# Projections of q, k and the gate z in one alternating order, spread over the whole scan

## The chip, the cores and the metric

One Trainium2 chip, all 8 cores. Every core runs the same program on its own data: 2 of the 16 prompt sequences (2048 tokens each) and 16 of the 128 sample sequences (8 tokens each). No core waits for another. The metric is the device time of the slowest core in microseconds (us). Before the change it is 3865.23 us, the median of three runs from 3862.40 to 3871.82.

## The reference

One decoder layer with two branches on the same normalised input. Cut to what matters here:

```python
h = rms_norm(x, norm_w)
q, k, v, z_a, z_s, xbc, dt_raw, g = split(h @ w_in)
# branch A: sliding-window attention
q = partial_rope(rms_norm(q), pos); k = partial_rope(rms_norm(k), pos)
o_a = window_attention(q, k, v, sinks)              # window 128, exp and a sum
# branch B: Mamba-2 scan, chunks of 128
xbc = silu(causal_conv(xbc)); xs, B, C = split(xbc)
dt = softplus(dt_raw + dt_bias); a_cs = cumsum(dt * A)
y = (C B^T * exp(segment sums of a)) (dt xs) + exp(a_cs) * (C @ state) + D_skip * xs
state = state * exp(a_cs[-1]) + B^T (decay * dt * xs)
y = grouped_rms_norm(y * silu(z_s)) * ssd_norm_w
p_a = (o_a * silu(z_a)) @ w_attn_proj ;  p_s = y @ w_ssd_proj
out = x + (sigmoid(g_a) * p_a + sigmoid(g_s) * p_s) @ w_out
```

What matters below is which nonlinear function each projection needs. The gate z, in its two parts z_a and z_s, goes through silu. The norms of q and k need a logarithm and an exponential. The scan's decays and the attention's scores need an exponential.

## The kernel before

The 4096 prompt tokens of a core go in 16 tiles of 256 tokens (t = 0 to 15, two chunks of 128 each). The sample tokens are a 17th tile, t = 16, which has its own order and is not touched here. `all_steps` writes one list of steps, a step being a tuple such as `('qk', t, ci)`. Five functions, one for each engine queue, walk this same list and emit what their engine has to do for each step. The list therefore fixes the order on TensorE, VectorE, ScalarE, GpSimd and SyncE alike, and a step that waits on an engine holds up everything behind it there.

A prompt tile has three stages in the list.

1. The 24 `xbc` projections with the causal convolution, mixed with the output projections of the tile before.
2. The z stage: 8 `zs` steps (one chunk and 512 columns each, 8 matmuls of 512 columns, silu on ScalarE, line 909) and 8 `za` steps (8 matmuls of 256 columns, silu, line 971). Among them stand the first four turns of the scan.
3. Everything else: `qk_turns` (10 projections of q and k, then v), the attention, the gates g, and the norms of the next tile, all spread among the other turns of the scan.

The steps that the prediction speaks of are these:

- `qk` is a projection on TensorE, line 560. `qev` copies its result and squares it on ScalarE (lines 951 and 952) and multiplies it by the cosine on VectorE (line 1232), which is what frees the PSUM bank. `qfin` forms for two `ci` the sum of squares and the rotated part (TensorE 639, 643), takes a logarithm and an exponential (ScalarE 959, 963) and finishes on VectorE (1238, 1244, 1250).
- The scan works by units of one chunk and one of 4 groups. `cb` is the product of C and B, `seg` forms the segment sums (TensorE 714 to 717), of which ScalarE takes the exponential (line 1029, tile `Eb`). `ebc` multiplies both on VectorE (1304), `y` needs that product (TensorE 727 to 738, VectorE 1325, 1330, 1338). `st` updates the state, `ysq` and `sb` are a square and a copy on ScalarE (1036, 1040).
- `sc` are the attention's scores, whose exponential is line 987. `gate` and `gtanh` are the gates g at the tile's end (1060 and 1068).

PSUM is a ring of 8 banks: each result takes the next bank in the order of the list, whatever it is. TensorE waits in `open_bank` until the result of eight places earlier has been released by the engine that reads it.

Weights come in groups of 1 MB (bfloat16, 512 columns) into four SBUF buffers, a ring as well, in the order of first use (`wpos`). `load_weights` on GpSimd's queue issues the next load as soon as the group four places earlier has been used for the last time, and these issues are in order. In tile 0 the weights come from the float32 originals and are written back as bfloat16 once.

ScalarE holds one table of functions at a time. The program has no line for it. A table load stands in the trace as ACT_TABLE_LOAD under the line of the activation that needed it.

Of the kernel before, what the change touches and what calls it, by code (L numbers as in the profile page):

```python
# [40 lines left out]
NCH = NT // 128  # L41
# [4 lines left out]
def is_last(t):  # L46
    return t < SMP and t % (SEQ // NT) == SEQ // NT - 1


def is_first(t):  # L50
    return t < SMP and t % (SEQ // NT) == 0


def spread(a, b):

    out, j = [], 0
    for i, turn in enumerate(a):
        out += turn
        while j < len(b) and j * len(a) < (i + 1) * len(b):
            out += b[j]  # L60
            j += 1
    for turn in b[j:]:
        out += turn
    return out


def spread_turns(a, b):

    out, j = [], 0
    for i, turn in enumerate(a):  # L70
        out.append(turn)
        while j < len(b) and j * len(a) < (i + 1) * len(b):
            out.append(b[j])
            j += 1
    return out + b[j:]


def chunks(t):
    return 1 if t == SMP else NCH


def rms_turns(t):
    return [[(k, t, c)] for c in range(chunks(t)) for k in ('rms', 'rmsT')]


def dt_turns(t):
    return [[(k, t, c)] for k in ('dt', 'dtl', 'prep') for c in range(chunks(t))]


def xbc_turns(t):  # L90
    turns = []
    for ci in range(24):
        turns.append([('xbc', t, ci)] + ([('csilu', t, ci - 2)] if ci >= 2 else []))
        if ci % 4 == 3 and (t == SMP or is_last(t)):
            turns[-1].append(('cvout', t, ci // 4))
    turns[-1] += [('csilu', t, 22), ('csilu', t, 23)]
    return turns


def z_turns(t):  # L100
    return [[('zs', t, g, c)] for g in range(4) for c in range(chunks(t))] + [[('za', t, ci)] for ci in range(8)]


def ssd_turns(t):

    units = [(t, c, g) for c in range(chunks(t)) for g in range(4)]
    turns = [[('rows', t, 0), ('xt', t, 0, 0)], [('xt', t, 0, 1)], [('btok', t, 0), ('dxe', t, 0, 0)], [('cb',) + units[0], ('dxe', t, 0, 1)]]
    turns += [[('seg',) + units[0], ('cb',) + units[1]], [('seg',) + units[1]], [('ebc',) + units[0]]]
    for u, x in enumerate(units):
        c, g = x[1:]  # L110
        more = c + 1 < chunks(t)
        turns.append([('y',) + x])
        turns.append(([('ebc',) + units[u + 1]] if u + 1 < len(units) else []) + ([('cb',) + units[u + 2]] if u + 2 < len(units) else []))
        if g == 0 and more:
            turns.append([('rows', t, c + 1)])
        turns.append([('seg',) + units[u + 2]] if u + 2 < len(units) else [])
        turns.append([('st',) + x] if t != SMP else [])
        turns.append([('ysq',) + x] + ([('sb',) + units[u - 1]] if u and t != SMP else []))
        if g == 1 and more:
            turns += [[('xt', t, c + 1, 0)], [('dxe', t, c + 1, 0)]]  # L120
        if g == 3:
            if t == SMP:
                turns.append([('sstate', t, 0)])
            elif not more:
                turns.append([('sb',) + x])
            turns.append([('yn', t, c)] + ([('xt', t, c + 1, 1)] if more else []))
            if more:
                turns += [[('btok', t, c + 1), ('dxe', t, c + 1, 1)]]
            turns += [[('yT', t, c, i)] for i in range(4)]
    return turns  # L130


def qk_turns(t):
    turns = []
    for ci in range(10):
        turns.append([('qk', t, ci)] + ([('qev', t, ci - 1)] if ci % 2 else []))
        if ci % 2:
            turns.append([('qev', t, ci)])
        elif ci:
            turns.append([('qfin', t, ci // 2 - 1)])  # L140
    turns += [[('v', t, c)] for c in range(chunks(t))]
    turns.append([('qfin', t, 4)])
    if t == SMP or is_last(t):
        turns[-1] += [('vout', t, 0), ('kout', t, 0)]
    return turns


def attn_turns(t):

    if t == SMP:  # L150
        return [[('asmp', t, b)] for b in range(NB)]
    turns, late = [], []
    for j in range(2):
        for c in range(2):
            for n, (e, kt) in enumerate((e, kt) for e in range(2) for kt in range(2)):
                turns.append([('sc', t, c, j, e, kt)] if not (is_first(t) and c == 0 and kt == 0) else [])
                if n and late:
                    turns[-1] += late.pop(0)
            late = [[('ad', t, c, j), ('an', t, c, j)], [('atn', t, c, j)]]
    return turns + [[]] + late  # L160


def gate_turns(t):
    return [[('gate', t, ci)] for ci in range(16)]


def tail_turns(t):
    turns = [[('pa', t, co)] for co in range(8)]
    turns += [[('ps', t, co)] for co in range(8)]
    return turns + [[('wo', t, g, c)] for g in range(2) for c in range(chunks(t))]  # L170


def all_steps():
    out = [x for turn in rms_turns(0) + dt_turns(0) for x in turn]
    for t in range(NPT + 1):
        if t == SMP:
            out.append(('scin', t, 0))
        x = xbc_turns(t)
        out += [y for turn in x[:4] for y in turn]
        out += spread(x[4:], tail_turns(t - 1) if t else [])  # L180
        if t != SMP:
            scan = ssd_turns(t)
            out += spread(z_turns(t), scan[:4])
            gates = gate_turns(t)
            norms = spread_turns(rms_turns(t + 1), gates[0:4])
            f = qk_turns(t) + spread_turns(attn_turns(t), norms + gates[4:8]) + spread_turns(dt_turns(t + 1), gates[8:16])
            out += spread(f, scan[4:])
            out.append(('gtanh', t, 0))
            if is_last(t):
                out.append(('sout', t, 0))  # L190
        else:
            gates = gate_turns(t) + [[('gtanh', t, 0)]]
            turns = z_turns(t) + [[('spre', t, g)] for g in range(4)] + qk_turns(t) + attn_turns(t) + ssd_turns(t) + gates + tail_turns(t)
            out += [y for turn in turns for y in turn]
    return out
# [73 lines left out]
def build_program():  # L269
# [36 lines left out]
    with es:  # L306
# [95 lines left out]
        unit = [u.bitcast(F32).rearrange("p (c n) -> p c n", c=8) for u in units]  # L402

        steps = all_steps()
        slot = {}
        for s in steps:
# [1404 lines left out]
```

## Time and profile before

| | before |
|---|---|
| median of 3 runs | 3865.23 us |
| profiled execution | 3856.06 us |
| its slowest core, span | 3854.9 us |
| cores | 3809.2 to 3854.9 us |
| TensorE busy | 2713.4 us (70%) |
| VectorE busy | 2176.8 us (56%) |
| ScalarE busy | 1631.3 us (42%) |
| mean granted TensorE clock | 0.856 |

The profile is of one execution and one core, the slowest. Busy time is the time in which an engine has an instruction under way. Every window and start below is counted from the first instruction of that core.

### The profile page before, as it was taken

The page shows a single profiled execution, that of the slowest core. Times are in us where ns is not written, and L with a number is a line of the kernel's source. Part 1 is how long each engine was busy: PE and PEld are TensorE (multiplying, and loading weights), DVE is VectorE, ACT ScalarE, POOL GpSimd, SP SyncE. Part 2 cuts the span into 40 slices and gives each one's busy share as a digit, 9 for nine tenths or more (in the row PEclk, how much of TensorE's full clock was granted, in tenths as well). Part 3 has the DMA queues.
Part 4 walks back from the last instruction along what each step waited for, and adds up shares of the span by engine and source line. Part 5 has one row for each costly group of instructions (what it writes and reads, how often), then busy time and mean ns, then how long its engine had stood idle before and what let it go on. Part 6 is the DMA issues. An engine that isn't in the chain of part 4 may idle for free.

```text
span 3854.9 us, 67271 instructions; the slowest of 8 cores (3809.2 to 3854.9 us)
## 1 busy us (share of the span) xinstructions
PE 2713.4 (70%) x20061; PEld 1818.1 (47%) x20274; DVE 2176.8 (56%) x4895; ACT 1631.3 (42%) x4025; POOL 349.7 (9%) x624
## 2 busy tenths in 40 slices
PE   3575787877787778878777778787878787664313
PEld 2243454545455555545454545454546464341213
DVE  5173474747474747474656666565756574430444
ACT  3251444545453536353535353545454544421200
POOL 1000000000000000001010001000000000114200
PEclk8787898989898989988898899898989898785556
DMA  7777435353535352626262535353534444379556
GB/s 163 168 179 190 178 138 194 136 190 133 190 130 196 120 201 102 219 72 238 106 217 103 205 127 198 134 192 140 192 136 170 144 152 174 80 232 159 104 174 208
DMA packets 205238, 624.90 MB, mean 162 GB/s; under 512 B 45796, under 2 KB 124772, under 8 KB 142600
## 3 DMA queue, kind: packets, MB, share of 16 engines
q0 software_dynamic: 104832, 520.93, 42.5%
q1 hardware_dynamic: 100056, 99.64, 8.2%
q8 instruction: 178, 2.92, 0.3%
q14 instruction: 172, 1.41, 0.1%
HBM read 593.20 MB, written 71.44 MB: 172 GB/s over the span
## 4 chain that ended last, share of the span: by engine, by line
PE 38%; DMA 29%; issue 12%; DVE 11%; ACT 7%; POOL 1%; DVEq 1%; SPq 0%; ACTq 0%; POOLq 0%
PE bank L560 15%; DMA wbuf<-wbf 13%; DMA wbf<-wbuf 7%; PE bank L779 4%; DMA sss<-gT 3%; PE bank L789 3%; PE bank L616 2%; DVE acc L1222 2%; PE bank L675 1%; PE bank L664 1%; DMA wbuf<-wall 1%; DMA sss<-qT 1%; PE bank L715 1%; ACT Eb L1029 1%; PE bank L717 1%
## 5 line engine op out<-in xcount | busy, mean ns | idle before, releaser
L560 PE MATMUL bank<-hT,wbuf 128*128 128x256 bf16 (+2 forms) x7888 | 1074.6, 289 | 212.2 <-DVE t L1232 102.1
L560 PEld LDWEIGHTS bank<-hT,wbuf 128*128 128x128 bf16 x7888 | 779.7, 104 | 436.3 <-issue 286.3
L1222 DVE SCALAR_TENSOR_TENSOR acc<-bank,prm_sb,acc 128x256 f32<-128x256 f32 x1152 | 548.3, 482 | 228.0 <-ACT acc L919 141.3
L1460 POOL DMA_DIRECT2D wbuf<-wbf x432 | 229.0, 530 | 3127.9 <-PE bank L560 2388.2
L919 ACT ACTIVATE acc<-bank,prm_sb 128x256 f32<-128x256 f32 x384 | 175.8, 466 | 491.5 <-PE bank L560 491.4
L779 PE MATMUL bank<-ynT,wbuf 128*128 128x256 bf16 (+1 forms) x2176 | 276.3, 285 | 80.4 <-DMA wbuf<-wbf 64.1
L616 PE MATMUL bank<-wbuf,hT 128*128 128x512 bf16 x1036 | 267.8, 412 | 90.1 <-DMA wbuf<-wbf 58.3
L935 ACT ACTIVATE xbcT<-acc,prm_sb 128x256 bf16<-128x256 f32 (+1 forms) x408 | 201.2, 497 | 181.7 <-DVE acc L1222 181.1
L779 PEld LDWEIGHTS bank<-ynT,wbuf 128*128 128x128 bf16 x2176 | 216.4, 103 | 125.6 <-issue 89.4
L1232 DVE SCALAR_TENSOR_TENSOR t<-bank,prm_sb,rope_sb 128x256 f32<-128x256 f32 x160 | 75.5, 479 | 340.6 <-ACT qsq L952 340.5
L1060 ACT ACTIVATE gT<-bank 128x256 bf16<-128x256 f32 (+1 forms) x272 | 99.4, 372 | 340.1 <-DMA sss<-gT 192.9
L616 PEld LDWEIGHTS bank<-wbuf,hT 128*128 128x128 bf16 x1056 | 106.6, 104 | 234.3 <-issue 142.1
L789 PE MATMUL bank<-wbuf,qT 128*128 128x512 bf16 x498 | 144.9, 435 | 77.1 <-DMA wbuf<-wbf 66.0
L909 ACT ACTIVATE zs<-bank 128x512 bf16<-128x512 f32 x132 | 78.8, 597 | 239.2 <-PE bank L616 239.2
L1295 DVE TENSOR_TENSOR dxe<-xtok,dte 128x1024 bf16<-128x1024 bf16 x66 | 80.3, 1218 | 167.1 <-ACT xtok L1011 167.1
L987 ACT ACTIVATE Pt<-bank 128x512 bf16<-128x512 f32 x248 | 147.9, 597 | 59.9 <-PE bank L656 59.5
L560 PE MATMUL bank<-zaT,wbuf 128*128 128x256 bf16 (+1 forms) x1088 | 142.2, 277 | 40.6 <-DVE acc L1222 25.6
L1029 ACT ACTIVATE Eb<-bank 128x512 bf16<-128x512 f32 x264 | 149.2, 603 | 26.8 <-PE bank L717 24.6
L656 PE MATMUL bank<-qT,kT 64*128 64x512 bf16 x248 | 98.9, 408 | 69.2 <-DVE kT L1255 30.2
L848 PE MATMUL bank<-Pt,dxe 128*128 128x128 bf16 x256 | 29.8, 309 | 149.1 <-DVE Pt L1424 149.1
L560 PEld LDWEIGHTS bank<-zaT,wbuf 128*128 128x128 bf16 x1088 | 104.6, 101 | 63.5 <-issue 48.7
L756 PE MATMUL bank<-cb_sb,yb 128*128 128x128 bf16 x528 | 60.7, 255 | 103.9 <-DVE yb L1356 81.4
(213 smaller groups left out, 4598.9 us busy)
## 6 DMA issues: line engine op xcount, KB each, us to landing
wbuf<-wbf POOLq DMA_DIRECT2D x432, 1024.0 KB, 7.1
xin<-xp SPq DMA_DIRECT2D x64, 512.0 KB, 11.9
wbuf<-wall POOLq DMA_DIRECT2D x27, 1024.0 KB, 10.3
wbf<-wbuf POOLq DMA_DIRECT2D x27, 1024.0 KB, 12.2
yp<-sttr SPq DMA_DIRECT2D x64, 256.0 KB
gT<-sssm SPq DMA_DIRECT2D x22, 512.0 KB, 4.5
sss<-gT SPq DMA_DIRECT2D x22, 512.0 KB, 5.5
qT<-sssm SPq DMA_DIRECT2D x10, 512.0 KB, 4.6
```

The lines of the kernel that those rows point to most:

```text
L560: i = T.matmul(bk[:, 0:n], lhsT=wbuf[ws][:, kc, cj * 128:(cj + 1) * 128], rhs=src[:, kc, 0:n], start=(kc == 0), stop=(kc == 7))
L616: i = T.matmul(bk[:, 0:512], lhsT=hT[t % 2][:, kc, c * 128:(c + 1) * 128], rhs=wbuf[ws][:, kc, :], start=(kc == 0), stop=(kc == 7))
L656: T.matmul(bk[:, 0:512], lhsT=kT[half, j, ko:ko + 128], rhs=qT[half, 4 * j:4 * j + 4, c * 128:(c + 1) * 128], start=True, stop=True).then_ ...
L779: i = T.matmul(bk[:, 0:n], lhsT=wps[ws][:, kc, co % 2 * 128:(co % 2 + 1) * 128], rhs=ynT[:, kc, 0:n], start=(kc == 0), stop=(kc == 15))
L789: i = T.matmul(bk[:, 0:512], lhsT=mT[:, kc, c * 128:(c + 1) * 128], rhs=wbuf[ws][:, kc, :], start=(kc == 0), stop=(kc == 7))
L919: A.activation(out=acc[j4][:, 0:n], in_=bk[:, 0:n], func=AF.Copy, scale=w0).then_inc(s_tap0, 1)
L935: A.activation(out=xbcT[:, ci, 0:n], in_=acc[ci % 4][:, 0:n], func=AF.Silu, bias=prm[:, P_CB + ci:P_CB + ci + 1], scale=1.0).then_inc(s_si ...
L987: A.activation(out=Pt[x % 8][:], in_=bk[:, 0:512], func=AF.Exp, scale=0.125).then_inc(free[b], 1)
L1029: A.activation(out=Eb[g % 2][:, h * 4:h * 4 + 4, :], in_=bk[:, 0:512].rearrange("p (h l) -> p h l", h=4), func=AF.Exp).then_inc(free[b], 1)
L1060: A.activation(out=gT[:, ci, 0:n], in_=bk[:, 0:n], func=AF.Copy).then_inc(free[b], 1)
L1222: V.scalar_tensor_tensor(out=a, in0=src, scalar=w, in1=a, op0=ALU.mult, op1=ALU.add).then_inc(s_taps, 1)
L1460: G.dma_start(out=wbuf[w][:], in_=wbf[g] if t else wall[g]).then_inc(ld_w[w], 16)
```

## The change

`all_steps` no longer puts the z stage ahead of the rest. A new function `zq_turns` makes one list out of both. For each pair of q or k projections it sets a `qk`, its `qev` and one z step, then the next `qk`, its `qev` and one z step. `qfin` of the pair before stands right behind the first `qk`. After five pairs (10 `qk`, 8 `zs`, 2 `za`) come the two `v` steps, the last `qfin`, and the six `za` that are left. The whole list is spread over all turns of the scan rather than over those from the fifth on. The number of steps is the same, 4101.

```diff
+def zq_turns(t):
+
+    z = [x for turn in z_turns(t) for x in turn]
+    turns = []
+    for m in range(5):
+        turns += [[('qk', t, 2 * m)] + ([('qfin', t, m - 1)] if m else []), [('qev', t, 2 * m), z.pop(0)]]
+        turns += [[('qk', t, 2 * m + 1)], [('qev', t, 2 * m + 1), z.pop(0)]]
+    turns += [[('v', t, c)] for c in range(NCH)] + [[('qfin', t, 4)]]
+    if is_last(t):
+        turns[-1] += [('vout', t, 0), ('kout', t, 0)]
+    return turns + [[x] for x in z]
...
             scan = ssd_turns(t)
-            out += spread(z_turns(t), scan[:4])
             gates = gate_turns(t)
             norms = spread_turns(rms_turns(t + 1), gates[0:4])
-            f = qk_turns(t) + spread_turns(attn_turns(t), norms + gates[4:8]) + spread_turns(dt_turns(t + 1), gates[8:16])
-            out += spread(f, scan[4:])
+            f = zq_turns(t) + spread_turns(attn_turns(t), norms + gates[4:8]) + spread_turns(dt_turns(t + 1), gates[8:16])
+            out += spread(f, scan)
```

ScalarE's queue, tile t = 11, from the first silu of the z stage. Before the change (`zs` and `zaT` are the silu results, `Eb` the scan's exponential, `rsq` logarithm and exponential of the norm, `qraw` and `qsq` the copies of q):

```order
L909 ACTIVATE zs<-bank 128x512 x4
L1011 ACTIVATE xtok<-bank 128x1024
L909 ACTIVATE zs<-bank 128x512 x3
L971 ACTIVATE zaT<-bank 128x256
L1023 ACTIVATE Btok<-bank 128x512
L971 ACTIVATE zaT<-bank 128x256 x4
L1018 ACTIVATE cbm<-bank 128x128
L971 ACTIVATE zaT<-bank 128x256 x3
L1029 ACTIVATE Eb<-bank 128x512 x2
```

The changed program has every line number higher by 12 or 13. Its queue in the same tile, from the second silu:

```order
L921 ACTIVATE zs<-bank 128x512
L1030 ACTIVATE cbm<-bank 128x128
L971 ACTIVATE rsq<-bank 128x256 x2
L975 ACTIVATE rsq<-rsq 128x256 x2
L1041 ACTIVATE Eb<-bank 128x512 x2
L1030 ACTIVATE cbm<-bank 128x128
L963 ACTIVATE qraw<-bank 128x256
L964 ACTIVATE qsq<-bank 128x256
L921 ACTIVATE zs<-bank 128x512
L1041 ACTIVATE Eb<-bank 128x512 x2
L963 ACTIVATE qraw<-bank 128x256
L964 ACTIVATE qsq<-bank 128x256
```

The sixteen silu stood in one block, ahead of the first exponential. Now silu (921) and exponential or logarithm (971, 975, 1041) follow each other by turns.

TensorE's queue, tile t = 11, at the start of the same stretch. Before:

```order
L616 MATMUL bank<-wbuf,hT 128x512 x8
L683 MATMUL bank<-cb_sb,PA 128x128
L684 MATMUL bank<-cb_sb,PU 128x128
L692 MATMUL bank<-cb_sb,xbcT 128x128 x8
L616 MATMUL bank<-wbuf,hT 128x512 x32
L692 MATMUL bank<-cb_sb,xbcT 128x128 x8
L616 MATMUL bank<-wbuf,hT 128x512 x24
L560 MATMUL bank<-hT,wbuf 128x256 x8
```

And now, in the changed program, where 628 is the old 616 and 572 the old 560:

```order
L572 MATMUL bank<-hT,wbuf 128x256 x8
L695 MATMUL bank<-cb_sb,PA 128x128
L696 MATMUL bank<-cb_sb,PU 128x128
L704 MATMUL bank<-cb_sb,xbcT 128x128 x8
L628 MATMUL bank<-wbuf,hT 128x512 x8
L704 MATMUL bank<-cb_sb,xbcT 128x128 x8
L572 MATMUL bank<-hT,wbuf 128x256 x8
L712 MATMUL bank<-cb_sb,xbcT 128x128 x4
L628 MATMUL bank<-wbuf,hT 128x512 x8
L718 MATMUL bank<-xbcT 128x128
L572 MATMUL bank<-hT,wbuf 128x256 x8
L651 MATMUL bank<-qsq,cb_sb 128x256 x2
```

The first projection is now one of q (a `qk`), and the second is the first of z, which takes its weights from the second group of the stretch rather than from the first.

## Rows read from the trace of the kernel before

**Rows 1.** The page, part 1: busy time of the engines; part 4: the chain.

```profile
PE 2713.4 (70%) x20061; PEld 1818.1 (47%) x20274; DVE 2176.8 (56%) x4895; ACT 1631.3 (42%) x4025; POOL 349.7 (9%) x624
...
PE 38%; DMA 29%; issue 12%; DVE 11%; ACT 7%; POOL 1%; DVEq 1%; SPq 0%; ACTq 0%; POOLq 0%
```

**Rows 2.** Windows: tile 11's z stage, q-k stage, rest; tile 12's first two; tile 0's.

```profile
core 4: us, PE busy (x) PEld busy (x) DVE busy (x) ACT busy (x) POOL busy (x), PEclk, DMA share, GB/s
...
2397.70:2424.80 27.10, 23.85 (x159) 14.31 (x160) 4.94 (x6) 11.14 (x22) 3.70 (x8) 1.00 0.99 351
2424.80:2468.90 44.10, 29.12 (x205) 19.08 (x206) 28.49 (x61) 23.47 (x66) 1.76 (x4) 0.84 0.29 103
2468.90:2530.50 61.60, 49.03 (x394) 31.47 (x399) 47.70 (x115) 37.39 (x95) 2.12 (x4) 0.92 0.22 76
2591.80:2663.40 71.60, 54.01 (x363) 33.99 (x366) 33.36 (x67) 34.62 (x88) 5.39 (x11) 0.88 0.56 195
87.20:213.40 126.20, 68.85 (x388) 40.42 (x393) 33.67 (x67) 37.16 (x94) 10.59 (x20) 0.76 0.68 157
```

**Rows 3.** Table loads of the whole span, groups by line on ScalarE.

```profile
L1068 ACT ACT_TABLE_LOAD x17 | 21.8, 1283 | 7.0 <-ACT gT L1060 6.6 <-DVE ynT L1361 0.4
L1029 ACT ACT_TABLE_LOAD x16 | 20.5, 1283 | 26.8 <-PE bank L717 26.8
```

**Rows 4.** Timeline of ScalarE around three table loads: start us, us, instruction.

```profile
43.34 0.47 ACT L919 ACTIVATE acc<-bank,prm_sb 128x256 f32<-128x256 f32 x1 [0.42 <-PE bank L560]
43.94 1.28 ACT L935 ACT_TABLE_LOAD   x1
45.23 0.51 ACT L935 ACTIVATE xbcT<-acc,prm_sb 128x256 bf16<-128x256 f32 x1
...
2425.53 1.28 ACT L1029 ACT_TABLE_LOAD   x1 [1.22 <-PE bank L717]
2426.83 1.09 ACT L1029 ACTIVATE Eb<-bank 128x512 bf16<-128x512 f32 x2
...
2529.24 1.28 ACT L1068 ACT_TABLE_LOAD   x1 [0.41 <-ACT gT L1060]
```

**Rows 5.** Timelines of tile 11: GpSimd's issue of two loads; TensorE's start of the z stage.

```profile
2396.78 1.07 POOL L1460 DMA_DIRECT2D wbuf<-wbf  x2 [13.92 <-PE bank L560]
...
2397.74 1.89 PE L616 MATMUL bank<-wbuf,hT 128*128 128x512 bf16 x8
...
2403.57 5.58 PE L616 MATMUL bank<-wbuf,hT 128*128 128x512 bf16 x23 [1.65 <-DMA wbuf<-wbf]
```

**Rows 6.** Timelines of tile 11's q-k stage: VectorE from 2431, TensorE from 2436.

```profile
2431.35 0.68 DVE L1325 TENSOR_TENSOR yt<-bank,ea 128x512 f32<-128x512 f32 x1
2433.00 0.69 DVE L1338 TENSOR_TENSOR yb<-yt,zs 128x512 bf16<-128x512 f32 x1 [0.17 <-ACT rsq L959]
2434.94 0.75 DVE L1250 TENSOR_TENSOR qT<-t,rsq 128x256 bf16<-128x256 f32 x2
2436.22 0.47 DVE L1232 SCALAR_TENSOR_TENSOR t<-bank,prm_sb,rope_sb 128x256 f32<-128x256 f32 x1
...
2436.84 1.87 PE L560 MATMUL bank<-hT,wbuf 128*128 128x256 bf16 x8 [4.13 <-DVE t L1232]
2458.51 0.66 PE L692 MATMUL bank<-cb_sb,xbcT 128*128 128x128 bf16 x8
2459.01 1.04 PE L560 MATMUL bank<-hT,wbuf 128*128 128x256 bf16 x8
```

**Rows 7.** ScalarE's groups in 2397.7 to 2468.9 us, tile 11: busy, mean ns, idle before.

```profile
L909 ACT ACTIVATE zs<-bank 128x512 bf16<-128x512 f32 x8 | 4.8, 597 | 10.1 <-PE bank L616 10.1
L951 ACT ACTIVATE qraw<-bank 128x256 bf16<-128x256 f32 x10 | 4.0, 398 | 2.2 <-PE bank L560 2.2
L1018 ACT ACTIVATE cbm<-bank 128x128 bf16<-128x128 f32 x5 | 1.4, 278 | 4.0 <-PE bank L706 4.0
L1036 ACT ACTIVATE zs<-yb 128x512 bf16<-128x512 bf16 x2 | 1.3, 639 | 0.0
L1040 ACT ACTIVATE Sb<-S 128x512 bf16<-128x512 f32 x1 | 0.6, 628 | 0.0
```

## The prediction

> **What bounds the kernel now.** I read the page first. No engine is full over the span: TensorE is busy for 70%, VectorE 56%, ScalarE 42%, and the chain that ended last is mixed, with 38% on TensorE, 29% on transfers and 12% issue [rows 1]. The share of ScalarE looks like room to spare, which is why I went on by stage. Tile 11 stands for the fifteen tiles 1 to 15. Its z stage lasts 27.1 us. TensorE is busy for 23.85 of them at the full granted clock (1.00), VectorE for only 4.94, and the DMA engines for a share of 0.99: the stage streams weights as fast as they come. The q-k stage behind it, up to the first exponential of the scores, lasts 44.1 us, and there nothing is full: TensorE 29.12, VectorE 28.49, ScalarE 23.47, DMA 0.29, granted clock 0.84 [rows 2]. What bounds it is the chain from engine to engine. Rows 6 show its worst link. After the `y` step VectorE works through three operations of `y` and six of `qfin`, from 2431.35 on, and only then frees the bank of a q projection at 2436.22; TensorE has stood for 4.13 us, and its next eight matmuls take 1.87 us where eight in a run take 1.04 (2459.01), so it resumes at the lower level of its clock, 1.2 in place of 2.4 GHz [rows 6].
>
> So the idea of the change finds real ground: 71.2 us for the two stages (71.6 in tile 12), of which TensorE could do the work in some 42. That estimate is 8 `zs` at 8 x 0.216 = 1.73 us (23 matmuls in 5.58 us, less the last one's tail) [rows 5], 8 `za` at 0.87 us, 20.8 in all, and 21 for the q-k stage without its idle time and at the full clock. I take 72 us as the mean of the stretch from the first z matmul to the first exponential of the scores.
>
> **The change, part by part.**
>
> *Work.* The matmuls, vector operations and activations are the same ones. The third stage from the scores on keeps its order, except that one `ysq` and one `sb` now stand ahead of the first `sc` and no longer behind it. That is 0.64 + 0.63 us of ScalarE [rows 7], 1.25 with the overlap, which the stretch takes over from the stage behind it.
>
> *Table loads.* This is what the diff does not show. Silu and tanh share a table, and logarithm and exponential another: before, there are two loads in each tile, one at the first `Eb` (x16) and one at `gtanh` (x17), 1.283 us each [rows 3]. Going through the new list and counting every change between the two kinds, I get 18 in a tile instead of 2, of which 17 fall in the stretch up to the scores instead of 1, and 290 in the program instead of 36. That is 254 more, 254 x 1.283 = 326 us of ScalarE. In the stretch it is 16 x 1.283 = 20.5 us per tile. A load starts only when the activation's input is there: the one at 2425.53 comes behind a wait of 1.22 us for TensorE's L717 [rows 4]. It cannot hide in the idle time ahead of it.
>
> What a load costs beside its own length I take from the one that interrupts a run of work: the activation at 43.34 ends at 43.81, the load starts at 43.94, and the next activation starts at 45.23, 0.01 us behind the load's end [rows 4]. So it is 0.14 us of gap, and the usual overlap of two activations is lost. I take 1.43 us for one, 16 x 1.43 = 22.9 us. The other end is the load at `gtanh`, behind 0.41 us of idle [rows 4]; 1.70 us for one, which would make 27.2.
>
> The Trainium skill, ScalarE: Activation LUTs, section What ACT_TABLE_LOAD costs, gives the load as about 1283 ns, which the trace confirms, and adds a drain of about 1380 ns to each. By that rule the sixteen would cost 42.6 us; the 0.13 us between an activation's end and a load at 43.94 speaks against it [rows 4].
>
> *ScalarE's floor.* In the 71.2 us it is busy for 11.14 + 23.47 = 34.6 us (34.62 in tile 12) [rows 2]. With 22.9 and 1.25 it is 58.8 us. TensorE's 42 and VectorE's 33.4 lie below. The stretch that nothing bounded now has ScalarE as its floor, at 58.8 against the 72 of today. If ScalarE never waited, a tile would win 72 + 1.25 - 58.8 = 14.5 us.
>
> *ScalarE's waits.* It does wait, so I went through the new order by hand with the durations of the rows. Four places stand out.
>
> (a) The start. The first z step now uses the second weight group of the stretch. Both loads were issued at 2396.78, and the second landed at 2403.57, when TensorE had used up the first one for 8 + 8 matmuls and then waited 1.65 us. That is 5.8 us after the stage's start at 2397.74 [rows 5]. In the new order TensorE has 1.4 us of work (`qk`, two transposes for `rows`, eight for `xt`) before it needs this group. It waits 4.4 us instead of 1.65, then starts at the lower clock, 3.4 us for the first `zs`. ScalarE loses about 6 us here.
>
> (b) The third z step takes the bank of the third q projection, eight places back, and stands right behind that projection's `qev` on ScalarE. ScalarE finishes the copies, VectorE needs 0.48 us to free the bank, TensorE 1.73 to 3.4 us for the `zs`: about 4 us of idle ScalarE, and then the table load.
>
> (c) The `cb` of the third unit takes the bank of the fifth q projection. VectorE frees that behind `qfin` and the first `y`, as in rows 6. Here TensorE stands some 3 us and resumes slowly, and ScalarE goes hungry over `cb`, `qev`, `zs` and `seg`: about 5 us.
>
> (d) One half of the fourth `seg` takes the bank of the ninth projection: 1 to 2 us with what hangs on it.
>
> Together 16 us, so the stretch takes 58.8 + 16 = 75 us. Against 72 + 1.25 that is 2 us longer per tile, in fifteen tiles 30 us.
>
> For the bounds of the waits I take 5 us, if VectorE keeps ahead, which leaves (a) alone, and the low price of (b) to (d) at zero; and 26 us, between my 16 and the 36.6 us for which ScalarE is idle in the stretch today (71.2 - 34.6). The first gives 63.8 us, 9.4 less a tile, 141 us in all. The second gives 85 us, 11.6 more a tile, 174 us in all.
>
> *Tile 0.* Its stretch lasts 126.2 us, with TensorE busy for 68.85 [rows 2]. It fetches float32 weights and writes them back; nine groups make 14 us each, in any order. ScalarE's 37.2 us and 24 more fit beside them. I take 0, from -10 to +5.
>
> *The other engines and queues.* The nine weight groups are now fetched over the whole stretch instead of six of them at a share of 0.99. The waits of the z stage for weights other than (a) go, and TensorE's gain from that is in the walk above. SyncE's input loads keep their place relative to the norms. The last tile does not change.
>
> **Sum.** 30 us on the profiled execution's 3856, 3886. The runs' median stands 9 us above that execution, so 3895 us.
>
> **The rivals.**
>
> *The cover works (faster).* VectorE gets its q work from the first moment, where it now idles through the z stage (4.94 of 27.1 us) [rows 2]. Each z step gives TensorE 1.7 us of work between links of the chain, so an `Eb` is ready before `y` asks for it. If (b) to (d) shrink to half or less, the stretch falls to 64 to 70 us and the kernel to about 3865 - 90 = 3775 us. It decides below 73 us of stretch. Against it: ScalarE is at 58.8 then, and every bank it holds is held longer.
>
> *The chains stack (much slower).* The place is the bank ring. ScalarE at 80% load releases late, TensorE stands for 3 or 4 us more often and spends more time at 1.2 GHz, where its 42 us of work weigh up to 84. With 10 us more a tile than I take, it is 3895 + 150 = 4045 us. For it: the granted clock of 0.84 in the q-k stage [rows 2]. It decides from a wait of 20 us.
>
> *A switch costs more than a load.* If each has the 0.41 us of the `gtanh` load, 254 x 0.27 = 69 us come on top, 3964 us. Beside it stands the drain of the page named above, 254 x 1.38 = 351 us and some 4245 us if nothing absorbs it, by the page's figure.
>
> *The loads do not appear*, because both kinds are served by one table or the loads are placed elsewhere. Then the floor is 36 us, TensorE's 42 rules, and with the waits the stretch is near 56 us: 17 a tile, 3610 us. The sixteen loads at L1029 speak against it [rows 3].
>
> **How the numbers follow.** Forecast 0.45, cover works 0.30, chains stack 0.17, dearer switch 0.05, no loads 0.03. A measurement of this kernel can tell about 0.3%, 12 us, from no change. Of the forecast's cases 0.08 lie within that, of the cover's 0.04. So faster 0.29, same 0.12, slower 0.59. The range that should hold the time 8 times in 10 goes from 3800 to 4010. It takes in half of the cover's cases and the milder half of the stacking chains. The likeliest case's own range is 3870 to 3970.
>
> **What would show it.** ACT_TABLE_LOAD x290, 1283 ns each, and ScalarE busy for about 1631 + 326 = 1957 us. From the first `qk` of tile 11 to the first exponential of its scores about 75 us, ScalarE busy for 56 to 58 of them; a wait for wbuf<-wbf of about 4.4 us ahead of the first `zs`; ScalarE's waits named PE L628 and L718. The stage behind it within 2 us of 61.6 [rows 2]. The forecast is wrong if the stretch is below 72 us, if ScalarE's waits in it are below 10 us or above 22, or if what stands behind it moves by more than 3 us a tile.

## The result, and the profile after

The changed kernel takes 3974.28 us (median of 4 runs, 3966.64 to 3988.86), where the kernel before takes 3866.34 beside it. It is slower by the ratio 1.0285, with a 95% interval from 1.0254 to 1.0316. Times are medians of all runs of a kernel, while the ratios compare only executions without the lower granted clock that comes over half of the chip in some of them and makes those a few per cent longer. The forecast had the direction and 30 us; the change costs 108.

The page of the changed kernel, its span, busy times and chain by engine:

```profile
span 3966.1 us, 67510 instructions; the slowest of 8 cores (3931.5 to 3966.1 us)
...
PE 2734.9 (69%) x20045; PEld 1829.3 (46%) x20274; DVE 2189.2 (55%) x4895; ACT 1947.3 (49%) x4279; POOL 350.4 (9%) x624
...
PE 37%; DMA 26%; ACT 13%; issue 12%; DVE 9%; POOL 1%; another core or an unknown queue 1%; DVEq 0%; ACTq 0%; SPq 0%; POOLq 0%
```

ScalarE has 254 instructions more and 316 us more of busy time, and its share of the chain went from 7% to 13% [rows 1]. The 254 are table loads. Their groups on ScalarE, by the line of the activation that needed them (columns: busy us, mean ns, idle before and its releaser):

```profile
L971 ACT ACT_TABLE_LOAD x65 | 83.4, 1283 | 38.4 <-PE bank L651 37.8
L921 ACT ACT_TABLE_LOAD x64 | 82.1, 1283 | 97.2 <-PE bank L628 96.5
L1041 ACT ACT_TABLE_LOAD x63 | 80.8, 1283 | 1.9 <-PE bank L729 0.5
L983 ACT ACT_TABLE_LOAD x63 | 80.8, 1283 | 17.9 <-PE bank L572 16.8
L1080 ACT ACT_TABLE_LOAD x17 | 21.8, 1283 | 7.0 <-ACT gT L1072 6.5 <-DVE ynT L1373 0.4
L999 ACT ACT_TABLE_LOAD x14 | 18.0, 1283 | 0.2
```

With the four single ones that are not shown they are 290, where rows 3 and three single ones made 36. So much was forecast. What the whole span doesn't tell is where the time went. For that I took from both timelines, for each prompt tile, the start of the stretch (its first projection of q or z), the first exponential of the scores, and the tanh of the gates at the tile's end. Means over tiles 1 to 15, in us:

| | convolution stage | stretch to the scores | behind the scores | tile |
|---|---|---|---|---|
| before | 68.8 | 72.5 | 63.3 | 204.6 |
| changed | 70.2 | 73.7 | 68.7 | 212.6 |

The merged stretch is only 1.2 us longer. The stage behind it, in which no projection was merged, is 5.4 us longer.

Both rows are of the slowest core, which is core 4 before and core 2 in the changed kernel, and the cores of one execution differ by up to 2 us in such a mean. Taken over all eight cores of the same two executions, the three stages last 69.2, 71.4 and 63.3 us before and 69.6, 73.5 and 68.2 us in the changed kernel. So the convolution stage grows by 0.3 us, the stretch by 2.0 and the stage behind the scores by 4.9, in fifteen tiles 5, 31 and 74 us.

The windows of tile 11 in the changed kernel answer to the second to fourth of rows 2 (busy us of each engine, granted clock, DMA share, GB/s):

```profile
core 2: us, PE busy (x) PEld busy (x) DVE busy (x) ACT busy (x) POOL busy (x), PEclk, DMA share, GB/s
2477.70:2550.00 72.30, 56.40 (x393) 34.79 (x398) 34.51 (x68) 55.08 (x107) 5.40 (x11) 0.93 0.56 199
2550.00:2618.90 68.90, 48.68 (x363) 31.26 (x367) 47.93 (x114) 36.30 (x94) 2.12 (x4) 0.85 0.18 64
```

In the stretch ScalarE is busy for 55.08 of 72.3 us, where it was busy for 34.6 of 71.2. Behind the scores no engine has over 0.3 us more work than before, all wait more, and the granted clock is 0.85 and no longer 0.92.

Inside the stretch the timelines show the places that had been walked through. TensorE (start us, us, instruction, idle before it and its releaser):

```profile
2483.35 3.54 PE L628 MATMUL bank<-wbuf,hT 128*128 128x512 bf16 x8 [3.39 <-DMA wbuf<-wbf]
...
2496.39 3.03 PE L628 MATMUL bank<-wbuf,hT 128*128 128x512 bf16 x8 [3.51 <-DVE t L1244]
...
2509.75 2.74 PE L628 MATMUL bank<-wbuf,hT 128*128 128x512 bf16 x8 [3.59 <-DMA wbuf<-wbf]
```

ScalarE, the same moments:

```profile
2486.99 0.60 ACT L921 ACTIVATE zs<-bank 128x512 bf16<-128x512 f32 x1 [5.30 <-PE bank L628]
...
2499.51 1.28 ACT L921 ACT_TABLE_LOAD   x1 [3.92 <-PE bank L628]
2500.80 0.60 ACT L921 ACTIVATE zs<-bank 128x512 bf16<-128x512 f32 x1
2501.42 1.28 ACT L1041 ACT_TABLE_LOAD   x1
2502.71 1.09 ACT L1041 ACTIVATE Eb<-bank 128x512 bf16<-128x512 f32 x2
...
2512.57 1.28 ACT L921 ACT_TABLE_LOAD   x1 [3.18 <-PE bank L628]
```

The first z step waits for the second weight group, the third for the bank of the third q projection, and the fifth for its weights. Each time TensorE starts again at the lower level of its clock: eight matmuls of 512 columns take 3.54, 3.03 and 2.74 us where 1.89 is usual [rows 5]. ScalarE waits 5.30, 3.92 and 3.18 us. The first of its silu needs no load; at the other two the load begins only behind the wait.

### The profile page after: what moved, and what is told of

Its sections match the earlier page's. It is cut to its first block, busy times and chain, and to the rows that moved or that the text cites. A ratio compares the mean times of both kernels' runs of the same rounds, so it can differ in the third digit from the quotient of the medians.

```text
span 3966.1 us, 67510 instructions; the slowest of 8 cores (3931.5 to 3966.1 us)
## 1 busy us (share of the span) xinstructions
PE 2734.9 (69%) x20045; PEld 1829.3 (46%) x20274; DVE 2189.2 (55%) x4895; ACT 1947.3 (49%) x4279; POOL 350.4 (9%) x624
## 3 DMA queue, kind: packets, MB, share of 16 engines
q14 instruction: 174, 1.43, 0.1%
## 4 chain that ended last, share of the span: by engine, by line
PE 37%; DMA 26%; ACT 13%; issue 12%; DVE 9%; POOL 1%; another core or an unknown queue 1%; DVEq 0%; ACTq 0%; SPq 0%; POOLq 0%
PE bank L572 13%; DMA wbuf<-wbf 12%; DMA wbf<-wbuf 7%; PE bank L628 5%; PE bank L791 5%; DMA sss<-gT 3%; PE bank L801 2%; DVE acc L1234 2%; PE bank L676 2%; ACT Eb L1041 2%; PE bank L687 2%; DMA sss<-qT 1%; DMA wbuf<-wall 1%; DVE Rr L1282 1%; ACT Rr L1010 1%
## 5 line engine op out<-in xcount | busy, mean ns | idle before, releaser
L628 PE MATMUL bank<-wbuf,hT 128*128 128x512 bf16 x994 | 286.3, 438 | 186.5 <-DMA wbuf<-wbf 98.5
L791 PEld LDWEIGHTS bank<-ynT,wbuf 128*128 128x128 bf16 x2176 | 216.9, 103 | 133.5 <-issue 96.5
L628 PEld LDWEIGHTS bank<-wbuf,hT 128*128 128x128 bf16 x1056 | 107.5, 107 | 319.3 <-issue 246.9
L801 PE MATMUL bank<-wbuf,qT 128*128 128x512 bf16 x498 | 142.9, 431 | 85.5 <-DMA wbuf<-wbf 72.7
L1273 DVE TENSOR_TENSOR Pt<-Pt,cb_sb 128x512 bf16<-128x512 bf16 x248 | 103.5, 422 | 148.7 <-ACT Pt L999 148.5
L921 ACT ACTIVATE zs<-bank 128x512 bf16<-128x512 f32 x132 | 79.0, 599 | 131.3 <-PE bank L628 130.6
L921 ACT ACT_TABLE_LOAD x64 | 82.1, 1283 | 97.2 <-PE bank L628 96.5
```

The lines of the kernel that those rows point to most:

```text
L628: i = T.matmul(bk[:, 0:512], lhsT=hT[t % 2][:, kc, c * 128:(c + 1) * 128], rhs=wbuf[ws][:, kc, :], start=(kc == 0), stop=(kc == 7))
L791: i = T.matmul(bk[:, 0:n], lhsT=wps[ws][:, kc, co % 2 * 128:(co % 2 + 1) * 128], rhs=ynT[:, kc, 0:n], start=(kc == 0), stop=(kc == 15))
L801: i = T.matmul(bk[:, 0:512], lhsT=mT[:, kc, c * 128:(c + 1) * 128], rhs=wbuf[ws][:, kc, :], start=(kc == 0), stop=(kc == 7))
L921: A.activation(out=zs[:, c, g * 512:(g + 1) * 512], in_=bk[:, 0:512], func=AF.Silu).then_inc(free[b], 1)
L1273: V.tensor_tensor(out=P, in0=P, in1=cb[:, C_M4 + kt * 128:C_M4 + (kt + 1) * 128].unsqueeze(1).to_broadcast([128, 4, 128]), op=ALU.mult).th ...
```

## The experiments

The theory after the result has two causes: table loads that eat what merging wins in the stretch, and a third stage whose order I had taken for unchanged. Spreading over all of the scan's turns, and not from the fifth on, shifts scan steps against the steps of attention and gates up to the tile's end. The rival for the second cause is that the merged stretch hands over TensorE and VectorE in a worse state, whatever order follows.

The means of each trace, over tiles 1 to 15 like those above, for its slowest core and in brackets over its eight cores, with the ratio of its times to the kernel before. The bracketed ones compare better from kernel to kernel, since the slowest core is not always the same one.

| kernel | stretch | behind the scores | ratio (95% interval) |
|---|---|---|---|
| before | 72.5 (71.4) | 63.3 (63.3) | 1 |
| changed | 73.7 (73.5) | 68.7 (68.2) | 1.0285 (1.0254 to 1.0316) |
| e1: changed, z activations copy | 65.4 (66.3) | 68.4 (68.4) | 0.9948 (0.9919 to 0.9978) |
| e2: changed, third stage of before | 73.3 (72.7) | 64.4 (64.3) | 1.0078 (1.0055 to 1.0101) |
| e3: first two stages of before, third of changed | 72.3 (71.5) | 67.4 (67.4) | 1.0169 (1.0139 to 1.0198) |
| e4: e1 and e2 together | 63.9 (64.3) | 63.2 (63.4) | 0.9715 (0.9693 to 0.9737) |
| e5, second time: third stage mixed | 74.2 (73.8) | 64.5 (64.4) | 1.0123 (1.0052 to 1.0195) |
| e6: z steps in batches | 69.2 (69.2) | 65.2 (65.1) | 0.9939 (0.9900 to 0.9979) |
| e7: before, with loads added | 78.8 (78.1) | 63.0 (63.0) | 1.0221 (1.0192 to 1.0251) |
| e8: changed, one step moved | 72.7 (73.2) | 68.0 (68.3) | 1.0238 (1.0190 to 1.0287) |
| e9: e6, second group later | 68.2 (68.2) | 64.8 (64.5) | 0.9897 (0.9869 to 0.9925) |

The diffs below are cut to the lines that matter. In them `first_score` gives the place of the tile's first `sc` in a list of steps, and `qk_turns`, `z_turns` and `spread` are functions of the kernel before.

**e1: no silu for z.**

```diff
-A.activation(out=zs[...], in_=bk[:, 0:512], func=AF.Silu).then_inc(free[b], 1)
+A.activation(out=zs[...], in_=bk[:, 0:512], func=AF.Copy).then_inc(free[b], 1)
...
-A.activation(out=zaT[:, ci, 0:n], in_=bk[:, 0:n], func=AF.Silu).then_inc(free[b], 1)
+A.activation(out=zaT[:, ci, 0:n], in_=bk[:, 0:n], func=AF.Copy).then_inc(free[b], 1)
```

> The changed kernel with its order untouched, but the 16 activations of the gate z (zs and za) of each tile copy and no longer take silu. This leaves out the silu of z, so the result is another; the activations have the same sizes, and the 16 extra table loads of a stretch have no reason left. Theory 1 (the loads fill ScalarE and use up what the merging wins in the stretch): 36 loads in all; the stretch from the first q projection to the first exponential of the scores falls from 73.7 us to about 60 (TensorE 42 us of work, and the waits for weights and banks), the stage behind it stays near 68.7; the kernel 3974 - 16 x 13.5 = 3760 us. Rival (the loads mostly lie beside waits that are there anyway): the stretch stays above 69, the kernel above 3900 us.

Measured: 3835.81 us, against 3858.96 for the kernel before in the same session. The loads are back to two in a tile, and a copy takes as long as a silu did (597 ns for a `zs`). The stretch fell by 8.3 us to 65.4 (by 7.1 over the eight cores), not by 13.5 to 60, and what is behind it stayed at 68.4; the traced execution took 3860.62 us, 25 above the median. The loads do cost the stretch its gain, but 7 to 8 us of it and not 13: of 22.9 us of ScalarE that sixteen loads take, the rest lay beside waits.

**e2: the third stage in the order of before.**

```diff
+            rest = spread_turns(attn_turns(t), norms + gates[4:8]) + spread_turns(dt_turns(t + 1), gates[8:16])
+            old = spread(qk_turns(t) + rest, scan[4:])
+            new = spread(zq_turns(t) + rest, scan)
+            late = set(old[first_score(old):])
+            out += [x for x in new if x not in late] + old[first_score(old):]
```

> The merged stretch of the changed kernel up to the first scores, and from there on the order of the kernel before, step for step (one ysq and one sb go back behind the first sc). Theory 1 (the third stage got 5.4 us longer because the scan's turns stand otherwise among its steps): the stage behind the first scores goes back from 68.7 to about 63.3 us with the stretch at 72.5, the kernel to 3974 - 15 x 6.6 = 3875 us, within 15 us of before. Rival (it is longer because the merged stretch leaves TensorE and VectorE without the lead that they had, whatever the order behind): that stage stays at 67 to 69 and the kernel at 3950 to 3975 us.

Measured: 3884.98 us, 10 us from what was expected. Behind the scores it takes 64.4 us with the very same order of steps in front (73.3). So the state that the stretch leaves is not what costs; some 1 us of the 5.4 is left to it.

**e3: the other half.** The same splice the other way round, with the first two stages of before and the third of the changed kernel.

```diff
+            old = spread(z_turns(t), scan[:4]) + spread(qk_turns(t) + rest, scan[4:])
+            new = spread(zq_turns(t) + rest, scan)
+            late = set(new[first_score(new):])
+            out += [x for x in old if x not in late] + new[first_score(new):]
```

> The other half: z stage and q-k stage of the kernel before, in its order, and from the first scores on the order of the changed kernel. 36 table loads. Theory 1 (order of the third stage): the stage behind the first scores takes about 68.7 us, the stretch 72.5 and one ysq and one sb, 1.3 more; the kernel 3866 + 15 x 6.5 = 3960 us. Rival (state left by the merged stretch): the stage stays at 62 to 63 us, the kernel at 3866 to 3875 us.

Measured: ratio 1.0169, slower than before by some 65 us, without a single merged step and with 36 loads. Behind the scores it takes 67.4 us. The shift of the third stage alone, which was not the purpose of the change, makes the kernel slower.

**e4: both edits.**

> Both edits at once: merged stretch with copies in place of the silu of z (which is left out), and behind the first scores the order of before. It shows what the merging is worth alone. If the two causes add up: stretch about 60, stage behind it about 63.3, the kernel 3866 - 16 x 12.5 = 3666 us. If the merged stretch costs the stage behind it something in any case, that stage stays above 66 and the kernel above 3710 us.

Measured: 3747.63 us. The causes add up. In ratios to the kernel before, the copy takes 3.4% off the changed kernel (1.0285 to 0.9948) and 3.6% off e2 (1.0078 to 0.9715), and the old third stage takes 2.1% off the changed kernel and 2.3% off e1. Each of these differences is known to some 0.3 or 0.4%. 2.1% of 3866 us are 80 us. But the level is 3748 and not 3666: without any extra load the merged stretch still takes 63.9 us, in which nothing is full. Tile 11 of this kernel, stretch and what is behind it:

```profile
2309.80:2372.70 62.90, 50.34 (x368) 32.12 (x366) 34.41 (x68) 34.80 (x89) 4.91 (x10) 0.95 0.55 206
2372.70:2435.50 62.80, 49.68 (x399) 31.20 (x399) 47.55 (x115) 37.40 (x96) 2.64 (x5) 0.92 0.28 93
```

ScalarE is busy for 34.8 of 62.9 us, as before, and behind the scores the clock is 0.92 again. Merging alone is worth 8.6 us a tile on the slowest cores (72.5 - 63.9) and 7.1 over the eight (71.4 - 64.3).

**e5: where in the third stage.** Changed order up to the fourth `yT` of the first chunk, the order of before from there.

```diff
+            late = old[old.index(('yT', t, 0, 3)) + 1:]
+            early = [x for x in new if x not in set(late)]
+            out += early + late
```

> The changed kernel up to the fourth transpose of y of the first chunk (yT), some 22 us behind the first scores, and the order of before from there to the tile's end. The timelines of tile 11 keep step in both orders for those 22 us (tenth exponential of the scores at 20.4 us before and 20.9 in the changed kernel, counted from the first) and part by 6.5 us behind it (37.6 against 44.1). Theory (the loss lies in the second half, where the third y of VectorE now stands ahead of two masks of the scores that TensorE waits for): the stage takes about 64.5 us instead of 68.7 and the kernel about 3895 us. Rival (the first half delays what only shows later, by the norm's start at 3.4 instead of 1.2 us): the stage stays above 67, the kernel above 3940.

Of the six runs of this kernel only the fastest, 3884.17 us, can be compared with the kernel before (the others took 3961.92 to 4033.63 us). It is some 0.7% above it, but one run gives no interval, so the kernel was run again:

> The same kernel as e5_half, since no comparison of that one came about: the changed kernel up to the fourth yT of the first chunk, the order of before behind it. Tiles 2 to 5 of its first trace, at the full share of the clock, had 63.8 to 64.6 us behind the first scores. Theory (the loss lies in the second half): that holds in all tiles, the kernel at about 3895 us. Rival (it shows later, through the norm's late start): above 67 us and 3940.

Measured: 64.5 us behind the scores, as with the whole stage of before (64.4), ratio 1.0123. The interval is wide (1.0052 to 1.0195), and takes in both the single run of the first time and e2, but the stage's length is plain. The loss lies in the second half, from about 22 us behind the first scores on. The one `ysq` and one `sb` that moved ahead of the scores stay there in this kernel, so they are not the cause.

**e8: one step.** The first `y` of the second chunk back behind the next `sc`.

```diff
+            part = spread(f, scan)
+            first = min(part.index(('sc', t, 0, 1, 0, kt)) for kt in range(2) if ('sc', t, 0, 1, 0, kt) in part)
+            y = part.index(('y', t, 1, 0))
+            if y < first:
+                part[y:first + 1] = part[y + 1:first + 1] + [part[y]]
+            out += part
```

> The changed kernel with one step per tile moved: y of chunk 1, group 0, goes behind the next sc, as it stood before. If the loss in the third stage comes from this step (its three vector operations ahead of the mask of the scores), the stage falls from 68.7 to about 65 us and the kernel to about 3920 us. Rival (the loss comes from the order of the whole second half, in several places): the stage stays above 67.5 us and the kernel above 3950 us.

Measured: 68.0 us behind the scores (68.3 over the eight cores, where the changed kernel has 68.2), ratio 1.0238, whose interval overlaps that of the changed kernel. So this step alone doesn't carry the loss. The waits of the stage show several places. Selected lines of the changed kernel, 2550 to 2618.9 us (engine and line, who it waited for, us in total, times, longest):

```profile
DVE Pt L1273 <- ACT Pt L999: 10.1, 6, 4.3
ACT hT L878 <- DVE sm L1154: 5.2, 2, 2.8
ACT cbm L1030 <- DVE Eb L1316: 4.2, 1, 4.2
...
PE bank L768 <- DVE yb L1368: 4.4, 1, 4.4
PE bank L744 <- DVE zaT L1285: 3.9, 2, 2.3
PE bank L589 <- DVE xn L1159: 3.2, 1, 3.2
PE bank L676 <- DVE Pt L1273: 2.8, 1, 2.8
```

And of the kernel before, 2468.9 to 2530.5 us, where every line number is lower by 12:

```profile
ACT cbm L1018 <- PE bank L706: 3.8, 1, 3.8
ACT hT L866 <- DVE sm L1142: 3.1, 2, 2.5
DVE Pt L1261 <- ACT Pt L987: 2.5, 2, 1.6
...
PE bank L756 <- DVE yb L1356: 4.2, 1, 4.2
PE bank L656 <- DVE ynT L1361: 2.2, 1, 2.2
PE bank L560 <- DVE zaT L1273: 1.6, 1, 1.6
PE bank L664 <- DVE Pt L1261: 1.0, 1, 1.0
```

VectorE's mask of the scores waits for ScalarE 10.1 us instead of 2.5, and TensorE stands for VectorE for 17.8 us in all, where it was 11.5. Which of the shifted steps does it is left open; that it is several is what e8 leaves as the likeliest, and it was not shown step by step.

**e7: loads where there is room.** The kernel before, in whose z stage every second activation takes the exponential, which makes the gate another function there.

```diff
-func=AF.Silu).then_inc(free[b], 1)
+func=AF.Exp if c and t != SMP else AF.Silu).then_inc(free[b], 1)
...
-func=AF.Silu).then_inc(free[b], 1)
+func=AF.Exp if ci % 2 and t != SMP else AF.Silu).then_inc(free[b], 1)
```

> The kernel before in its own order, but every second activation of the gate z in the prompt tiles takes the exponential and not silu (so the gate is another function there). It adds 14 table loads to the z stage of each tile, 260 in all, where ScalarE is idle for 16 of 27 us. Theory 1 (a load costs 1.43 us of ScalarE and the stage stretches by what exceeds its room): ScalarE needs 11.1 + 20 = 31 us in a stage of 27, so 4 to 6 us a tile, the kernel 3866 + 80 = 3945 us. Rival (a load costs its full price wherever it stands, since it starts only when its input is there): 14 x 1.43 = 20 us a tile, 4185 us. Rival of the other sign (loads vanish in the idle time of a stage that streams weights): within 10 us of before.

Measured: 3945.78 us, where 3945 was expected. The kernel's time agrees better than its step: the stretch grew by 6.3 us a tile (6.7 over the eight cores), where 4 to 6 were expected. Its load groups, 240 in the z steps:

```profile
L971 ACT ACT_TABLE_LOAD x128 | 164.2, 1283 | 15.7 <-PE bank L560 13.5
L909 ACT ACT_TABLE_LOAD x112 | 143.7, 1283 | 97.3 <-PE bank L616 95.7
```

Fourteen loads of 1.28 us are 18 us. What shows of them is about the part that ScalarE had no room for: in tile 11 it is idle for 3.2 us ahead of its second load at 2469.05, and from there on load and activation follow each other without a wait to the end of the z steps at 2495.5. Its timeline gives the price of one load where ScalarE is saturated:

```profile
2470.34 0.60 ACT L909 ACTIVATE zs<-bank 128x512 bf16<-128x512 f32 x1
2470.96 1.28 ACT L909 ACT_TABLE_LOAD   x1
2472.25 0.60 ACT L909 ACTIVATE zs<-bank 128x512 bf16<-128x512 f32 x1
2472.87 1.28 ACT L909 ACT_TABLE_LOAD   x1
```

From one activation to the next it is 1.91 us. Where another activation follows such a `zs` without a load or a wait, in the changed kernel, it is 0.50:

```profile
2490.26 0.60 ACT L921 ACTIVATE zs<-bank 128x512 bf16<-128x512 f32 x1 [0.58 <-PE bank L628]
2490.76 0.27 ACT L1030 ACTIVATE cbm<-bank 128x128 bf16<-128x128 f32 x1
```

So a switch costs 1.41 us, 0.13 above the load itself. The Trainium skill, ScalarE: Activation LUTs, section What ACT_TABLE_LOAD costs, says 1283 ns for the load and a drain of some 1380 ns beside it. Every trace here has the 1283 ns. This one doesn't show the drain: the load starts 0.02 us behind the end of the activation.

**e6: fewer switches, all the work.** With the third stage of e2, and the merged part in this order:

```diff
+    turns = [z[0], q[0], z[1], z[2], e[0], z[3], q[1], e[1]]
+    turns += [q[2], f[0] + e[2], q[3], e[3], q[4], f[1] + e[4]]
+    turns += [q[5], z[4], z[5], e[5], z[6], z[7], q[6], f[2] + e[6]]
+    turns += [q[7], e[7], q[8], f[3] + e[8]]
+    turns += [q[9], e[9], v[0], v[1], f[4]] + z[8:]
```

Here q, e, f, v and z are the `qk`, `qev`, `qfin`, `v` and z steps.

> All the work, nothing left out. The merged stretch with the z steps in three batches (4 zs, 4 zs, 8 za) between the q projections, a z step first, so that 5 table loads fall in the stretch instead of 17 (100 in the kernel instead of 290), and the order of before behind the first scores. Theory 1 (the loads took 9 us of the stretch, the third stage's order 4 to 5): between the merged stretch without any extra load (63.9 us) and that with 16 more (73.3), at 63.9 + 4 x 0.6 = 66 us; the stage behind it 63.3 to 64.4; the kernel about 3785 us, 2% faster than before. Rival (what helped was the fine alternation, and batches bring back the idle chains of before): the stretch at 70 to 72 us, the kernel at 3840 to 3870 us.

Measured: 3832.73 us, ratio 0.9939. It is faster than both kernels. Against the kernel before it gains 0.6%, a third of the 2% that was expected. Its stretch takes 69.2 us, where 66 was expected, and 65.2 us go behind the scores, where 63.3 to 64.4 were expected. The traced execution was a long one of this kernel (3872.72 us), but its quicker cores 0 to 3 have 69.0 and 64.8 us as well. The timeline of TensorE in tile 5 shows what was missed:

```profile
1187.60 1.87 PE L581 MATMUL bank<-hT,wbuf 128*128 128x256 bf16 x8 [4.71 <-DMA wbuf<-wbf]
...
1211.42 1.03 PE L581 MATMUL bank<-hT,wbuf 128*128 128x256 bf16 x8 [2.08 <-DVE t L1253]
...
1227.19 3.01 PE L581 MATMUL bank<-hT,wbuf 128*128 128x256 bf16 x16 [3.67 <-DVE t L1253]
```

The first q projection, second in the stretch, waits for its group, and two later ones wait for banks as in rows 6.

**e9: the second weight group later.**

```diff
-    turns = [z[0], q[0], z[1], z[2], e[0], z[3], q[1], e[1]]
+    turns = [z[0], z[1], q[0], e[0], z[2], z[3], q[1], e[1]]
```

> All the work, the batches of e6_batches with one exchange: the two zs of the first weight group stand first, and the first q projection, which needs the second group, comes behind them. In e6_batches TensorE waited 4.7 us for that group, at 1.9 us into the stretch. Theory (a group lands some 6 us after the stretch's start whatever the order, so what counts is the work that stands before its first use): the wait falls to about 2.5 us, the stretch from 68 to about 66 us, the kernel from 0.994 to about 0.985 of before, 3810 us. Rival (the wait only moves, to the third group or to the banks of the q projections): stretch and kernel within 0.2% of e6_batches, 3830 us.

Measured: 3816.59 us, ratio 0.9897. The same tile of this kernel:

```profile
1176.69 1.03 PE L581 MATMUL bank<-hT,wbuf 128*128 128x256 bf16 x8 [1.60 <-DMA wbuf<-wbf]
1179.79 1.89 PE L637 MATMUL bank<-wbuf,hT 128*128 128x512 bf16 x8 [1.84 <-DMA wbuf<-wbf]
```

The group lands 6.2 us behind the stretch's start at 1170.47. The wait for it fell from 4.71 to 1.60 us and another of 1.84 us came up for the third group, so the rival has a part. The stretch went from 69.2 to 68.2 us, where 66 was expected. In the kernel's time it is half of what was expected beyond e6, and the two intervals overlap a little. It is the fastest complete kernel of the study, 1% below before.

## Why the prediction was wrong

*Table loads.* Right, in number (290, 17 in the stretch) and price: 1.43 us taken, 1.41 measured. ScalarE is busy for 1947 us, 1957 forecast.

*ScalarE's floor and waits in the stretch.* Near in sum: 75 us forecast, 73.7 measured on the mean, 72.3 in tile 11. ScalarE is busy there for 55.1 us (56 to 58 forecast) and waits for 17.2 (16 forecast). That the waits agree so well is in part luck: 12.4 us of them stand at (a) to (c), the rest at places that weren't named. Of the places, (a) was a wait of 3.39 us in tile 11, and 4.89 to 5.27 in tiles 3 to 5, for 4.4, and 5.30 us of ScalarE for 6. (b) was 3.92 for 4. (c) had the place but not the cause: just ahead of that `cb` the fifth z step waited 3.59 us for weights, which cost ScalarE 3.18 us for 5. Its group can be fetched only when the first q group has had its last use, and I had let that load arrive in time. (d) was 0.84 us of TensorE (at 2529.96) for 1 to 2. The growth I forecast for the stretch with the `ysq` and `sb` in it was 3 us; it is 1.2 on the slowest cores and 2.0 over the eight. Two sums were loose. 58.8 + 16 is 1.6 us above 72 + 1.25, which makes 23 us in fifteen tiles and not 30. And 23 matmuls in 5.58 us are 0.24 us each and not 0.216, by which TensorE's 42 us would be 44; both stay far below ScalarE's 58.8.

*The third stage.* This is the step that failed: "The third stage from the scores on keeps its order, except that one `ysq` and one `sb` now stand ahead of the first `sc`". It doesn't keep it. The scan starts one stage earlier, its 62 turns are spread over another list, and so most of its steps stand one or a few places earlier beside the attention and the gates. I compared the queues at the start of the stretch and read the third stage only as far as the first scores. The term was -1.25 us a tile and was in truth +5.4 (+4.9 over the eight cores). Experiments e2 and e3 show it from both sides: 5.4 us fall to 1.1 when the order is put back, and 4.1 come up when it alone is changed. In the kernel that is some 80 us of the 108, by the ratios of the changed kernel and e2.

*The convolution stage* is 1.4 us longer on the slowest cores (68.8 to 70.2), and I had nothing for it. Over the eight cores it is 0.3 us (69.2 to 69.6), 5 us in fifteen tiles, so most of the 1.4 is the difference between two cores. No run separates a cause for the rest.

*Tile 0* was taken at 0 and is 2.4 us shorter (269.6 to 267.2): the stretch fell from 126.2 to 117.8 and the stage behind it grew by 4.7.

*Rivals.* "The cover works" was half true: the gain of merging is real, 8.6 us a tile in e4, but the loads took all of it back (63.9 to 73.3). "The loads do not appear" had the stretch at 56 us; e4, which is that case, has 63.9. "The chains stack" was to come from a wait of 20 us in the stretch, and there it is 17.2. "A switch costs more than a load" had 3964 us, close to the measured time, but this is chance: its price was 1.70 us a load and 1.41 were measured.

The signs that were to show the forecast wrong included one for the stage behind the scores, a move of more than 3 us a tile. It was that one that came. The time lies inside the range of 3800 to 4010 us, but not for the reason given for its upper part.

## What to carry to other kernels

When a list is spread over another one, a change in the length of either can shift every pair behind it. Compare the order of each queue to the end of the loop body, above all in the parts that were not meant to change, and where a part that was not meant to change has moved, put its old order back and measure both.

Ahead of interleaving two streams on ScalarE count how often the table of functions would change. Batches of steps of one kind (5 loads in the stretch instead of 17) kept about a third of the gain here: e9 is 1.0% faster than the kernel before, and e4, which has no extra load, 2.9%.

## What the runs showed of the hardware

A switch of tables in a saturated ScalarE costs 1.41 us (e7), and the load waits for the data of the activation that it serves: of the 97.2 us of idle time ahead of the silu loads at L921, 96.5 were waits for TensorE's L628, and the loads stand behind these waits, not in them. A pause of TensorE of 3.39 us (2483.35) costs 1.65 us more behind it, as the next `zs` takes 3.54 us for 1.89.
